# The state-space stage of a hybrid encoder rewritten as a pipeline of chunk slots

**Profile.** How to read it: one execution, slowest core, us unless ns; L and a number is a source line. 1 busy time by engine, 2 the same in 40 slices (tenths; PEclk the granted TensorE clock), 3 DMA queues, 4 the chain that set the end, 5 groups by cost and what they waited for, 6 DMA issues and landing times. The chain is left out here.

```text
span 5412.6 us, 96098 instructions; the slowest of 8 cores (5390.0 to 5412.6 us)
## 1 busy us (share of the span) xinstructions
PE 4376.8 (81%) x30248; PEld 2586.0 (48%) x30248; DVE 2365.2 (44%) x5294; ACT 2368.0 (44%) x6305; POOL 1325.2 (24%) x1622
## 2 busy tenths in 40 slices
PE   1888788887788839989978787877888878497998
PEld 1553444443344417656655445443444334375665
DVE  6463254454544433523246623455445454153323
ACT  2674255555555422323227624455554555032221
POOL 1000043233443232211110001344333344122111
PEclk9998878877778859999989998767887777698999
DMA  5443200000000045641014511000000000667100
GB/s 145 72 86 67 48 13 9 21 21 21 21 3 19 10 81 138 144 98 48 32 46 85 101 45 25 21 21 17 5 21 21 21 9 3 130 161 151 48 32 32
DMA packets 144954, 283.42 MB, mean 52 GB/s; under 512 B 20144, under 2 KB 97072, under 8 KB 140336
## 3 DMA queue, kind: packets, MB, share of 16 engines
q0 software_dynamic: 30880, 127.35, 13.2%
q1 hardware_dynamic: 113584, 149.92, 9.2%
HBM read 328.55 MB, written 67.63 MB: 73 GB/s over the span
## 5 line engine op out<-in xcount | busy, mean ns | idle before, releaser
L1391 POOL TENSOR_TENSOR s_MT<-s_E,s_CBT 128x512 bf16<-128x512 bf16 x512 | 605.4, 1196 | 542.2 <-ACT s_E L1236 530.3
L1236 ACT ACTIVATE s_E<-p_bk,s_bias_tok 128x128 bf16<-128x128 f32 x2048 | 569.6, 371 | 144.6 <-PE p_bk L1058 117.4
L1379 POOL TENSOR_TENSOR s_xdec<-s_xs_bf,s_dtdec 128x256 bf16<-128x256 bf16 x480 | 306.9, 656 | 1141.0 <-ACT s_xs_bf L1161 666.1
L1691 PE MATMUL p_mf<-s_w,s_ffu 128*128 128x512 bf16 x2048 | 534.6, 382 | 49.2 <-DMA s_w<-w_ff 41.3
L1676 PE MATMUL p_mf<-s_hT,s_w 128*128 128x256 bf16 x4096 | 534.1, 274 | 0.1
L1004 PE MATMUL p_bk<-s_hT,s_Wg 128*128 128x512 bf16 x2048 | 477.0, 391 | 58.6 <-DMA s_Wg<-w_g 41.2
L1740 ACT ACTIVATE s_rl<-p_mf 128x256 f32<-128x256 f32 x512 | 196.2, 383 | 712.1 <-PE p_mf L1676 682.8
L1676 PEld LDWEIGHTS p_mf<-s_hT,s_w 128*128 128x128 bf16 x4096 | 401.5, 98 | 152.2 <-issue 4.2
L1820 DVE TENSOR_TENSOR s_ffu<-s_rl 128x256 bf16<-128x256 f32 x256 | 108.3, 424 | 646.3 <-ACT s_rl L1740 631.5
L1630 POOL TENSOR_TENSOR s_ffu<-s_rl 128x256 bf16<-128x256 f32 x256 | 176.8, 690 | 778.3 <-ACT s_rl L1740 717.9
L1642 PE MATMUL p_mf<-s_yTb,s_wssd 128*128 128x256 bf16 x2048 | 248.2, 275 | 131.8 <-DMA s_yTb<-yTd 131.8
(11 more groups left out here) (181 smaller groups left out, 8029.5 us busy)
## 6 DMA issues: line engine op xcount, KB each, us to landing
s_hin<-hres SPq DMA_DIRECT2D x64, 512.0 KB, 4.3
s_w<-w_ff POOLq DMA_DIRECT2D x64, 512.0 KB, 30.6
s_Wg<-w_g POOLq DMA_DIRECT2D x16, 1536.0 KB, 12.1
hres<-s_hin SPq DMA_DIRECT2D x48, 512.0 KB, 2.9
s_tab<-rpbt POOLq DMA_DIRECT2D x32, 644.0 KB, 7.1
s_rb<-recs SPq DMA_DIRECT2D x32, 512.0 KB, 4.8
yTd<-s_yTst SPq DMA_DIRECT2D x64, 256.0 KB, 2.1
s_yTb<-yTd SPq DMA_DIRECT2D x16, 1024.0 KB, 8.6
```

The lines of the kernel that those rows point to most:

```text
L1236: ins = act.e.activation(out=E[d_][:, cc * 128:(cc + 1) * 128], in_=bk[3 + d_][:, cc * 128:(cc + 1) * 128], func=AF.Exp, bias=s.bias_tok[: ...
L1379: pool.e.tensor_tensor(out=xdec[i % 2][:, d_, :].rearrange("p (r d) -> p r d", r=4), in0=xs_bf[:, c, :].rearrange("p (r d) -> p r d", r=4) ...
L1391: pool.e.tensor_tensor(out=MT[r % 2][d_][:], in0=E[d_][:], in1=CBT[:, cb * 4:(cb + 1) * 4, :].rearrange("p a b -> p (a b)"), op=ALU.mult). ...
L1691: ins = pe.e.matmul(psO[i][:], lhsT=u[j % 6][:, (i // 2) * 128:(i // 2 + 1) * 128], rhs=w2[fc // 2][:, fc % 2, (i % 2) * 512:(i % 2 + 1) * ...
```

**Starting point.**

| | us |
|---|---|
| time before, median of 3 (lowest, highest) | 5572.61 (5409.65, 5877.65) |
| the profiled execution, own time | 5414.17 |
| its span, slowest core | 5412.6 |
| spans of the 8 cores | 5390.0 to 5412.6 |
| mean granted TensorE clock | 0.846 to 0.849 |
| busy: PE, DVE, ACT, POOL | 4376.8, 2365.2, 2368.0, 1325.2 |

**Reference program.**

```python
xbc = silu(centred_dwconv(xbc, conv_w, conv_b))          # 5 taps over the tokens
xs, bm, cm = jnp.split(xbc, [D_INNER, D_INNER + SSD_GROUPS * D_STATE], axis=-1)
dt = softplus(dt_raw + dt_bias); a = -exp(a_log)
# one direction, per chunk:
a_cs = jnp.cumsum(adt, axis=-1)
lmat = exp(where(tril, a_cs[..., :, None] - a_cs[..., None, :], -inf))
y_diag = einsum('bcgls,bcgrls,bcsgrp->bclgrp', C @ B^T, lmat, x * dt)
states = einsum('bclgn,bcgrl,bclgrp->bcgrpn', B, exp(a_cs[..., -1:] - a_cs), x * dt)
h_next = h * exp(a_cs[..., -1]) + states                 # scan over the chunks
y_off  = einsum('bclgn,bcgrpn,bcgrl->bclgrp', C, h, exp(a_cs))
# both directions, then
y = (y_f + y_b + xs * d_skip) * silu(z)
y = y * rsqrt(mean(y * y over the 256 of a group) + eps) * ssd_norm_w
ys = y @ w_ssd_br
```

**Change tried.** The main phase becomes a loop over 158 slots. A quarter is four slots (4 chunks, 512 tokens). In quarters 0 to 31 the four channel blocks of group `Q // 4` are projected and convolved; one slot makes one step of the forward scan of group k together with one step of the backward scan of group k-1; the outputs of a group are formed from chunk 15 down to chunk 0 beside its backward scan, so that the backward state is used as it is made. Values that outlive a quarter sit in 6 places that are given out in turn.

```diff
+def ssd_quarter(Q):
+    g, q = (Q // 4 - 1, 4 - Q % 4) if Q % 4 else (Q // 4 - 2, 0)
+    return (g, q) if 0 <= g < 8 else None
+def ssd_scan(T):
+    k, i = (T - 4) // 16, (T - 4) % 16
+    if T < 4 or k > 8 or i == 15:
+        return None
+    return i, k, k if k < 8 else None, k - 1 if k > 0 else None
 # TensorE, main phase
-            for g in range(8):
-                for k in range(3):
-                    proj_u(g, k)
...
-                for i in range(NT):
-                    if i < NT - 1:
-                        scan_mm(g, i)
-                    z_tile(g, i)
...
-                for cb in range(4):
-                    for r in range(4):
-                        seg_head(g, cb, r)
-                        if r > 0:
-                            ydiag_head(g, cb, r - 1)
-                        if cb > 0:
-                            yoff_chunk(g, cb - 1, r)
+            for T in range(SSD_SLOTS):
+                Q, i = T // 4, T % 4
+                if i == 0:
+                    if made(Q) and Q % 4 == 0:
+                        heads(Q // 4)
+                    for j in range(8):
+                        if ssd_quarter(Q):
+                            seg(Q, j)
+                        if made(Q):
+                            project(Q, 0, j)
+                    ydiag(T - 1)
+                    ztile(T)
+                    state(T)
+                    yoff(T)
+                    continue
+                conv(Q - 1 if i == 1 else Q, (3, 1, 2)[i - 1], 0)
+                if made(Q):
+                    for kc in range(8):
+                        project(Q, i, kc)
+                ydiag(T - 1)
+                state(T)
+                if i == 1:
+                    conv(Q, 0, 1)
+                if i == 2:
+                    cbt(Q - 1, 1)
+                ztile(T)
+                if i == 2:
+                    bt(Q)
+                yoff(T)
+                if i != 2:
+                    turn(Q - 2, i // 2)
 # decays: x * d_skip no longer a matmul with a diagonal, one matmul with the identity
-                    pe.e.matmul(o, lhsT=Dsk[:, r, :], rhs=rhs, start=False, stop=True)
+                pe.e.matmul(bD, lhsT=K.identb[:], rhs=xD[T % 2][:], start=True, stop=False)
 # the bias is part of the matmul (rows written to memory in the preparation and read
 # back 4 chunks at a time), so one exponential of 512 columns holds the 4 heads of a chunk
-                            for cc in range(4):
-                                c = cb * 4 + cc
-                                ins = act.e.activation(out=E[d_][:, cc * 128:(cc + 1) * 128], in_=bk[3 + d_][:, cc * 128:(cc + 1) * 128],
-                                                       func=AF.Exp, bias=s.bias_tok[:, c, head:head + 1])
+                    for j in range(8):
+                        act.wait_ge(seg_ps, (l, Q, j))
...
+                        act.e.activation(out=E[j][:], in_=bS[j % 2][:], func=AF.Exp).then_inc(e_sb.sem, e_sb.up((l, Q, j)))
 # the product with C B^T, 128x512 bf16, goes from GpSimd to VectorE
-                            pool.e.tensor_tensor(out=MT[r % 2][d_][:], in0=E[d_][:],
-                                                 in1=CBT[:, cb * 4:(cb + 1) * 4, :].rearrange("p a b -> p (a b)"), op=ALU.mult).then_inc(
+                    dve.e.tensor_tensor(out=MT[T % 2][d_][:].rearrange("p (r x) -> p r x", r=4), in0=E[j][:].rearrange("p (r x) -> p r x", r=4),
+                                        in1=CBT[:, ssd_place(g, c), :].unsqueeze(1).broadcast_to([128, 4, 128]), op=ALU.mult).then_inc(
 # the states of both directions as one 512-column step: add on VectorE, decay on GpSimd
+                    ins = dve.e.tensor_tensor(out=S[T % 2][:, lo:hi], in0=Sd[T % 2][:, lo:hi], in1=bSt[:, lo:hi], op=ALU.add)
+                pool.e.tensor_tensor(out=Sd[(T + 1) % 2][:, lo * 256:hi * 256].rearrange("p (r x) -> p r x", x=64),
+                                     in0=S[T % 2][:, lo * 256:hi * 256].rearrange("p (r x) -> p r x", x=64),
+                                     in1=s.dec[:, k, i + 1, lo * 4:hi * 4].unsqueeze(2).broadcast_to([128, (hi - lo) * 4, 64]), op=ALU.mult).then_inc(
```

More of the change, by code:

```diff
@@ L68, in prep_shared @@
     o["c_mb"] = np.where(l_ <= j, 0.0, NEG).astype(f)
[L69 to L72, removed]
+    segl, segr = np.zeros((128, 2, 4, 128), f), np.zeros((128, 2, 4, 128), f)
+    for r in range(8):
+        segl[r, :, r % 4, :] = 1.0
+        segr[8 + r, :, r % 4, :] = 1.0
+    o["c_segl"], o["c_segr"] = segl.reshape(128, 1024), segr.reshape(128, 1024)
     last = np.zeros((128, 128), f)
@@ L902, in dve_prog @@
                 by_dve.sem, by_dve.up((l, "adt")))
+            for half in range(2):
+                dve.wait_ge(by_pe, (l, "cum", half))
+                ins = dve.e.tensor_copy(out=acs[:, half * 8:(half + 1) * 8, :], in_=psC[half][:])
+            ins.then_inc(by_dve.sem, by_dve.up((l, "acs")))
             dve.wait_ge(by_dve, (l, "adt"))
@@ new lines, in dve_prog @@
+            dve.e.tensor_tensor(out=last_bc[:], in0=last_bc[:], in1=acs[:], op=ALU.subtract).then_inc(by_dve.sem, by_dve.up((l, "rest")))
+            for k in range(12):
+                dst = acsHL[k // 4][32:64] if k < 8 else bHL[1]
+                cb = k % 4
+                rows = slice(32, 64) if k < 8 else slice(0, 64)
+                hi = acsHL[k // 4][32:64, cb * 512:(cb + 1) * 512] if k < 8 else bHL[0][:, cb * 512:(cb + 1) * 512]
+                lo = hi if k < 8 else bHL[1][:, cb * 512:(cb + 1) * 512]
+                dve.wait_ge(by_act, (l, "hi", k))
+                dve.e.tensor_tensor(out=lo, in0=psT[k % 2][rows, :], in1=hi, op=ALU.subtract).then_inc(
+                    by_dve.sem, by_dve.up((l, "lo", k)))
@@ new lines, in ssd_main_phase @@
+        CT = K.sb(st, "CT", [128, N_BLK * 512], BF16)
+        CBT = K.sb(st, "CBT", [128, N_BLK * 4, 128], BF16)
+        Bt = K.sb(st, "Bt", [128, N_BLK * 4, 128], BF16)
+        BT = [K.sb(st, "BT", [128, 512], BF16) for _ in range(2)]
+        prevb = [K.sb(st, "prevb", [128, 256], BF16) for _ in range(2)]
+        S = [K.sb(st, "S", [128, 512], F32) for _ in range(2)]
+        Sd = [K.sb(st, "Sd", [128, 512], F32) for _ in range(2)]
+        xdec = [K.sb(st, "xdec", [128, 2, 256], BF16) for _ in range(2)]
@@ L971, in ssd_main_phase @@
[L971 to L983 removed]
+        bU = [K.ps(st, "bU", [128, 512], F32) for _ in range(2)]
+        bZ = K.ps(st, "bZ", [128, 512], F32)
+        bS = [K.ps(st, "bS", [128, 512], F32) for _ in range(2)]
@@ L992, in into, with heads @@
                 taken[b] = (ev, key)
-                return bk[b]
-            def u_there(g, k, n):
-                for m in range(max(n - 1, 0), min(n + 1, 3) + 1):
-                    pe.wait_ge(u_dve if m % 2 and k < 3 else u_act, (l, g, k, m))
-            def proj_u(g, k):
-                for n in range(4):
-                    b = into(3 + n % 2, u_dve if n % 2 and k < 3 else u_act, (l, g, k, n))
+            nu = [0]
+            def heads(G):
+                b = nu[0] % 2
+                nu[0] += 1
+                into(("U", b), hd_sb, (l, G))
+                pe.wait_ge(wu_d[G % 2], (l, G, 1))
+                for k in range(4):
@@ new lines, in conv @@
+            def conv(Q, k, b):
+                if not made(Q):
+                    return
+                G, n = made(Q)
+                into(("S", b), cv_sb, (l, Q, k))
+                pe.wait_ge(by(k), (l, Q, k))
+                pe.wait_ge(hd_zero, (l, Q))
+                if n == 0:
+                    pe.wait_ge(hd_sb, (l, G))
+                pe.wait_ge(dg_d[G % 2], (l, G, 1))
+                if k in (1, 2):
+                    pe.wait_ge(cb_d[G % 2], (l, G))
+                    pe.e.matmul(bS[b][:], lhsT=K.onesb[:], rhs=s.convb_r[G % 2][:, (k - 1) * 512:k * 512], start=True, stop=False)
+                    for tt in range(4):
+                        for j in range(5):
+                            ins = pe.e.matmul(bS[b][:, tt * 128:(tt + 1) * 128], lhsT=U[Q % 2][:, k, tt * 128 + j:tt * 128 + j + 128],
+                                              rhs=dg[G % 2][:, k, j, :], start=False, stop=tt == 3 and j == 4)
+                else:
+                    for j in range(5):
+                        ins = pe.e.matmul(bS[b][:], lhsT=dg[G % 2][:, k, j, :], rhs=U[Q % 2][:, k, j:j + 512], start=j == 0, stop=j == 4)
+                ins.then_inc(cv_ps.sem, cv_ps.up((l, Q, k)))
@@ new lines, in bt, with cbt @@
+            def bt(Q):
+                if not made(Q):
+                    return
+                into("D", bt_sb, (l, Q))
+                pe.wait_ge(cv_sb, (l, Q, 0))
+                for cc in range(4):
+                    ins = pe.e.transpose(out=bT[:, cc, :], in_=BT[Q % 2][:, cc * 128:(cc + 1) * 128], identity=K.identb[:])
+                ins.then_inc(bt_ps.sem, bt_ps.up((l, Q)))
+            def cbt(Q, b):
+                if not made(Q):
+                    return
+                into(("S", b), cbt_sb, (l, Q))
```

(128 more changed lines are left out.)

883 lines of the change are left out of this document (432 added, 451 removed).

**Effect.** The edit saved 14.6% of the run time.

| | before | after |
|---|---|---|
| time, median (lowest, highest) | 5498.3 us (5409.65, 5877.65), 4 runs | 4781.79 us (4623.38, 4846.0), 4 runs |
| the profiled execution: slowest span | 5412.6 us | 4621.5 us |
| mean granted TensorE clock of the cores | 0.846 to 0.849 | 0.940 to 0.943 |
| busy: PE, DVE, ACT, POOL | 4376.8, 2365.2, 2368.0, 1325.2 us | 3841.8, 2320.3, 2047.4, 1326.3 us |

The kernel is faster: the ratio of the times is 0.8538, 95% interval 0.8488 to 0.8587.

What follows compares the result with a forecast made beforehand. TensorE was to bound the main-phase slots without filling them: 1030 us against 1265 a phase, preparation some 10 us longer a layer, so 2 x 225 = 450 us less, from 5414 to about 4960 us, between 4730 and 5240.

Steps and rivals of the forecast that it cites:

- What bounds the phase: SSD main phases: no engine fills them, clock 0.78 and 0.76; ScalarE and GpSimd alternate in the output step, about 72 us a group.
- TensorE would bound the new slots, without filling them: Main-phase slots: TensorE 6.3 us a slot, VectorE 5.3, ScalarE 4.8, GpSimd 3.9; five queues in fixed order wait for each other.
- The length of a full slot: Main phase, the 108 slots in which both halves run: 7.5 us each, 810 us together.
- The base of the sum: The two SSD main phases before the change: 1264 and 1265 us; the new 1030 us was set against 1265.
- The ends and the preparation: Main phase: 20 producing slots 90 us, 20 consuming 110, last ones 20; longer preparation some 10 us a layer.
- The strongest way to the other side: Main phase: single PSUM banks and eight exponentials chain engines, 10 us slots, low clock, kernel about 5500 us; slower given 0.03.

**Why the prediction was right about the direction and too small.**

**Main cause.** The changed kernel is 791 us faster (5412.6 to 4621.5 us) because the production of one group (its projections, convolutions and forward scan) and the outputs of the group before now run side by side. That keeps TensorE fed and at full clock: in the first phase its idle time fell from 253 to 121 us and its busy time from 1067 to 785 us, at a mean clock of 0.97 in place of 0.77. With every operation kept but the halves apart again, the kernel took 5373 us (up to some 190 us of it, by estimate, are gaps between the halves that only this arrangement has). With the overlap kept, and the exponential again in four pieces (without their bias) and its product with C B^T again on GpSimd, it took 4697 us. In the old order the same two operations made cheap brought only 118 us.

**What bounds the phase.** The prediction said that no engine filled the two phases and that TensorE ran at a clock of 0.78 and 0.76 there. That was right. It blamed the exchange between ScalarE's exponentials and GpSimd's products for the output step. That was half right: GpSimd did wait 530 us for exponentials, but TensorE was busy 82% of the output step at the clock 0.50, and with the exchange made cheap in the old order it was busy 9 of 10 us there at the same clock. The clock fell behind a scan step with waits of about 0.7 us, in which TensorE was busy 5 to 6 of 8 us, and three waits of 0.6 to 1.8 us at the start of the outputs; in the 701 us of full slots it was 1.00 throughout. The Trainium skill, "TensorE: Matmul & The Clock Gate", section "HAM oscillation — how this bites in real kernels", tells of a kernel that waits for a DMA in every step of its loop and starts each step at the low clock. The trace agrees that waits inside a loop bring the clock down; here the waits were for other engines, and none before the fall was longer than 1.8 us.

**TensorE would bound the new slots, without filling them.** Right in the shares: 641 of 701 us busy (91%) at clock 1.00, VectorE 74%, ScalarE 66%, GpSimd 55%. By slot that is 5.9, 4.8, 4.3 and 3.6 us, against the forecast's 6.3, 5.3, 4.8 and 3.9. Right only in part as a bound: with 0.43 us of TensorE's work a slot left out, the full slots gave back 0.12 us, and the rest became waits. The product on VectorE took 0.49 us, where 0.69 had been assumed, and the exponential of 512 columns 0.60 us, as assumed.

**The length of a full slot.** This step failed: 7.5 us were taken for a slot in which both halves run and 6.5 us measured, 109 us less for the 108 slots of a layer. The forecast allowed 1.2 us of idle TensorE a slot for queues that wait for each other, a guess without a row behind it; it was 0.56 us. The other 0.4 us is TensorE's work, 5.9 in place of 6.3 us. The eight exponentials in one slot of four, feared as a chain, hold TensorE 1.5 us once in 26 us and some tenths more, as projection matmuls stand between them in its queue.

**The base of the sum.** This step failed too. The phases of the kernel before were taken to last from 651 to 1915 and from 3330 to 4595 us; the last store of y stands at 1971 and at 4616 us, and the second phase starts at 3295 us. The base was 1320 us and not 1265, another 55 us a layer.

**The ends and the preparation.** Producing slots took 74 us (forecast 90), the consuming and last ones 131 (130). Together the phase took 906 and not 1030 us. The stretches with the longer preparation grew by 15 and 23 us (forecast 10 each). In two layers the phases give 2 x 124 = 248 us and the base 111 us, less 18 us for the preparation: the 341 us between the forecast gain of 450 and the measured 791. The full slots are 218 us of it and the base 111 us. So the time that compares with the 5414 us of the forecast, 4623 us, lies below its range of 4730 to 5240 us. The direction was no luck: it was argued from laying projection beside the outputs, which is what brought the gain, though the removed exchange was given an equal place. The size missed by two terms that erred the same way.

**The strongest way to the other side**, slots of 10 us at a low clock because single PSUM banks and the burst of exponentials chain the engines, did not come: no stretch of full slots was below clock 1.00. The burst is a tight place all the same: with each exponential in four pieces, 81 us more of ScalarE in both layers, the kernel took 41 us more.

**What to carry to other kernels.**

When a stage has a part in which one engine is full and a part in which all engines wait in a chain, laying the two side by side is worth more than making the chain's operations cheap: here 673 us (5294.2 to 4621.5 us, both with the cheap operations, though some 110 us of it can belong to the smaller changes beside) against 118 us (5412.6 to 5294.2 us, both in the old order). The waits of the chain cost twice, once as idle time and once more as a lower clock for what follows (in the first phase 132 us and, by estimate, 220 us), so read the granted clock in stretches of a few microseconds and not as a mean of the stage. Before a phase is forecast, take its start and its end from the first and the last instruction of its tiles, and not from slices of the page.

**What the runs showed of the hardware.**

TensorE's clock can be low where TensorE itself is busy 7.6 of 8 us. In the kernel before it fell to 0.50 at the start of a group's outputs, behind a scan step in which TensorE was busy 5 to 6 of 8 us, and did not rise for the next 75 us (1397 to 1472 us), through all outputs of that group, the first 48 of which had it busy 82% of the time.

VectorE's operations take longer beside a busy GpSimd. The normalising product, 128x256 float to bf16, in the old-order kernel whose products moved off GpSimd, in the changed kernel, and in the changed kernel with the products with C B^T back on GpSimd (minimum, median, maximum in ns):

```profile
L1310 DVE TENSOR_SCALAR s_Yn<-s_Yg,s_ss x256: 344/347/356, 764.4 to 4495.7; 128x256 bf16<-128x256 f32 x128
```

```profile
L1456 DVE TENSOR_SCALAR s_Yn<-s_Yg,s_ss x256: 340/572/1131, 801.7 to 3822.0; 128x256 bf16<-128x256 f32 x128
```

```profile
L1443 DVE TENSOR_SCALAR s_Yn<-s_Yg,s_ss x256: 345/697/1241, 803.4 to 3896.7; 128x256 bf16<-128x256 f32 x128
```

It takes 347 ns beside a resting GpSimd, 572 ns in the median beside one that is 55% busy, and 697 ns beside one that is 84% busy, up to 1131 and 1241 ns. The Trainium skill, "SBUF — State Buffer", section "Who interferes with whom", says that the two engines share a pair of ports, and that VectorE contends for it in its modes with two ports, which this kind of operation can enter; whoever issues first then holds the pair for the whole instruction. The trace agrees in the spread; that the ports are the cause is not shown by itself.

An exponential of 128 columns took 371 ns in the mean with a bias from a tile and 290 ns without, 81 ns apart. The Trainium skill, "ScalarE: Activation LUTs", section "What ACT_TABLE_LOAD costs", gives about 93 ns for each such operand; the trace is near it.
